# Forming expert gates in six blocks of 56 tokens, with a new split of the one-hot work between VectorE, ScalarE and GpSimd

**Profile.** One profiled execution on the slowest core, in us unless ns is written; L12 is line 12 of the kernel. 1 busy time (PEld: TensorE's weight loads), 2 busy tenths in 40 slices (PEclk: granted clock), 3 DMA queues, 4 the chain that ended last, 5 costly groups with the idle time before them and its releaser, 6 DMA issues. The chain is left out here.

```text
span 3764.9 us, 45574 instructions
## 1 busy us (share of the span) xinstructions
PE 3582.5 (95%) x15346; PEld 2492.5 (66%) x15346; DVE 2693.7 (72%) x5705; ACT 628.5 (17%) x1536; POOL 1905.1 (51%) x1593
## 2 busy tenths in 40 slices
PE   7999997899999999999989999879999999999998
PEld 3445576777776777767655456777777777777765
DVE  4424598897878777777665356998888787777677
ACT  3212216510000000000021231282000000000000
POOL 0011019866666566666501100597567665666662
PEclk9999999999999999999989999999999999999999
DMA  9711206999999999999951012199999999999997
GB/s 396 298 59 53 101 26 105 264 406 408 408 408 408 401 408 408 408 408 408 373 188 40 28 69 85 40 155 356 406 408 409 408 408 400 408 408 408 408 408 269
DMA packets 496520, 1116.54 MB, mean 297 GB/s; under 512 B 201360, under 2 KB 240400, under 8 KB 495104
## 3 DMA queue, kind: packets, MB, share of 16 engines
q0 software_dynamic: 175104, 637.61, 42.6%
q1 hardware_dynamic: 316768, 463.63, 35.7%
q10 hardware_dynamic: 4512, 13.76, 1.0%
HBM read 1068.68 MB, written 46.12 MB: 296 GB/s over the span
## 5 line engine op out<-in xcount | busy, mean ns | idle before, releaser
L1509 PE MATMUL ps<-big,y_nat 128*128 128x336 f32 x4096 | 1199.3, 446 | 4.4 <-ACT gates_area L1617 3.1
L1509 PEld LDWEIGHTS ps<-big,y_nat 128*128 128x128 f32 x4096 | 774.3, 190 | 337.2 <-ACT big L1594 3.4
L2110 POOL DMA_INDIRECT big<-in_peer_u,gates_area x608 | 765.9, 1260 | 404.4 <-DVE kn_area L1896 238.8
L2121 POOL DMA_INDIRECT big<-in_peer_v,gates_area x608 | 712.6, 1172 | 435.4 <-DVE big L1914 305.6
L1914 DVE SCALAR_TENSOR_TENSOR big<-big,kn_area 128x1024 f32<-128x1024 f32 x608 | 784.5, 1290 | 197.3 <-DMA big<-in_peer_v,gates_area 189.7
L1896 DVE CUSTOM_DVE_ANT_0 big<-big,y_nat 128x1024 f32<-128x1024 f32 x608 | 741.1, 1225 | 152.2 <-DMA big<-in_peer_u,gates_area 150.0
L1624 ACT ACTIVATE gates_area<-ps 128x336 f32<-128x336 f32 x256 | 115.1, 450 | 1813.5 <-PE ps L1509 1813.4
L1522 PEld LDWEIGHTS ps<-gates_area,y_nat 128*128 128x128 f32 x2048 | 369.3, 193 | 64.8 <-issue 64.6
L1522 PEld LDWEIGHTS ps<-gates_area,big 128*128 128x128 f32 x2048 | 363.7, 190 | 61.2 <-issue 61.2
L1522 PE MATMUL ps<-gates_area,y_nat 128*128 128x208 f32 x2048 | 386.0, 342 | 0.0
L1522 PE MATMUL ps<-gates_area,big 128*128 128x208 f32 x2048 | 381.0, 339 | 0.0
(11 more groups left out here) (294 smaller groups left out, 3316.9 us busy)
## 6 DMA issues: line engine op xcount, KB each, us to landing
y_nat<-in_peer_ut SPq DMA_DIRECT2D x256, 512.0 KB, 7.5
y_nat<-in_peer_v SPq DMA_DIRECT2D x128, 512.0 KB, 7.9
big<-in_peer_v SPq DMA_DIRECT2D x128, 512.0 KB, 7.7
big<-in_w_mod SPq DMA_DIRECT2D x24, 2048.0 KB, 14.5
expert_gates<-big SPq DMA_DIRECT2D x8, 4096.0 KB, 22.1
gates_area<-expert_gates SPq DMA_DIRECT2D x128, 136.0 KB, 6.3
kn_area<-expert_gates SPq DMA_DIRECT2D x128, 136.0 KB
big<-in_w_in SPq DMA_DIRECT2D x8, 2048.0 KB, 15.4
```

The costliest lines, as they stand in the source:

```text
L1509: last = pe.matmul(ps[:, 6 + par, 0:NX], u_s[par][:, k, :], h_t[:, k, X0:ND], start=(k == 0), stop=(k == KD - 1))
L2110: pool.indirect_dma_start(out=u_ring[:, k % USLOTS, :], out_offset=None, in_=io["peer_u"][:, :], in_offset=bass.IndirectOffsetOnAxis(ap=ro ...
L2121: pool.indirect_dma_start(out=v_ring[:, k % VSLOTS, :], out_offset=None, in_=io["peer_v"][:, :], in_offset=bass.IndirectOffsetOnAxis(ap=ro ...
```

**Old kernel.**

| what | value |
|---|---|
| time, median of 3 runs | 3768.51 us (3765.38 to 3775.24) |
| the profiled execution's own time / its span | 3766.68 us / 3764.9 us |
| busy in the span | PE 95%, VectorE (DVE) 72%, GpSimd (POOL) 51%, ScalarE (ACT) 17% |
| gates stage of layer 1 | about 606 to 716 us, 42 groups |
| matmuls of one group (L1500) | 2.02 us |
| evacuation of one group (L1594) | 1.02 us |
| GpSimd TENSOR_SCALAR 128x640, outside this stage (L943) | 1.82 us |
| dense stage of layer 1, 724 to 1886 us | PE busy 1145.16 of 1162 us |
| PE waits for the weighing (L1884) in 720 to 1886 us | 16.4 us in 14 waits |

**Reference program.**

```python
def peer(h, w_pq, sub_keys, expert_u, expert_v):
    ...
    best, pos = lax.top_k(cand.reshape(T, PEER_HEADS, -1), PEER_TOPK)
    idx = jnp.take_along_axis(cand_idx.reshape(T, PEER_HEADS, -1), pos, axis=-1)
    gate = jax.nn.softmax(best, axis=-1).astype(h.dtype)
    def block(args):
        tb, ib, gb = args
        act = jax.nn.gelu(jnp.einsum('td,thkd->thk', tb, expert_u[ib]))
        return jnp.einsum('thk,thkd->td', gb * act, expert_v[ib])
    ...
```

**Change tried.** VectorE makes all eight tokens of `hot1` and `hot2` unscaled, in one operation each, and reads the indices from PSUM, where the transposes left them. ScalarE scales 4 or 3 of the eight `hot1` tokens, GpSimd the others in one in-place multiplication that waits for VectorE's `hot1`. The gates are kept in six blocks of 56 tokens, of which five are stored, with two values of j side by side in DRAM. The dense stage loads gates for two j at once. ScalarE no longer copies the kept tokens into the loaded tile; VectorE weighs with two operations, one for the 280 loaded tokens, one for the 56 kept. Small tiles change places in SBUF.

```diff
-KEPT = P // 2
+BLOCKS = 6
+KEPT = NX // BLOCKS
 GW = NX - KEPT
+BY_BLOCK = KEPT // OCT
-BY_SCALAR = (4, 5, 4, 5)
-BY_POOL = (2, 2, 2, 1)
+BY_SCALAR = (4, 3, 4, 3)
...
+            def gate_pair(sp, q, place):
+                sp.dma_start(g_s[place], gate_dram[bass.ds(q, 1)].rearrange("a p t -> p (a t)")).then_inc(s_gs[place], 16)
...
+                    def store(b):
+                        sp.wait_ge(s_fe, BY_BLOCK * (b + 1))
+                        sp.dma_start(gate_dram[:, :, 2 * KEPT * b:2 * KEPT * (b + 1)].rearrange("q p t -> p q t"),
+                                     gate_s[b % 2].rearrange("p (q s) t -> p q (s t)", s=2)).then_inc(s_gst[b % 2], 16)
...
# ScalarE
-                        act.wait_ge(s_oh, up_to(n, BY_VECTOR) + 1)
+                        act.wait_ge(s_oh, 2 * n + 1)
...
-                    def kept(j, par):
-                        if j >= 2:
-                            act.wait_ge(s_h, j - 1)
-                        act.activation(g_s[par][:, GW:NX], gate_s[1][:, j, :], ACT.Copy).then_inc(s_ge, 1)
...
# VectorE
-                        some = BY_SCALAR[n % 4]
-                        dve.tensor_tensor(hot1[:, n % HOTS, 0:some, :], iota_k[:, :].unsqueeze(1).broadcast_to([P, some, N_KEYS]),
-                                          choice_t[:, i % 2, OCT * g:OCT * g + some].unsqueeze(2).broadcast_to([P, some, N_KEYS]),
-                                          ALU.is_equal).then_inc(s_oh, 1)
-                        dve.tensor_tensor(hot2[:, n % HOTS, :, :], iota_k[:, :].unsqueeze(1).broadcast_to([P, OCT, N_KEYS]),
-                                          choice_t[:, i % 2, P + OCT * g:P + OCT * (g + 1)].unsqueeze(2).broadcast_to([P, OCT, N_KEYS]),
-                                          ALU.is_equal).then_inc(s_oh, 1)
-                        for tt in range(some, OCT - BY_POOL[n % 4]):
-                            t = OCT * g + tt
-                            dve.tensor_scalar(hot1[:, n % HOTS, tt, :], iota_k[:, :], choice_t[:, i % 2, t:t + 1],
-                                              choice_t[:, i % 2, 2 * P + t:2 * P + t + 1], ALU.is_equal, ALU.mult).then_inc(s_oh, 1)
+                        wide = [P, OCT, N_KEYS]
+                        for q, hot in enumerate((hot1, hot2)):
+                            dve.tensor_tensor(hot[:, n % HOTS, :, :], iota_k[:, :].unsqueeze(1).broadcast_to(wide),
+                                              ps[:, 6 + i % 2, q * P + OCT * g:q * P + OCT * (g + 1)].unsqueeze(2).broadcast_to(wide),
+                                              ALU.is_equal).then_inc(s_oh, 1)
...
-                        dve.tensor_tensor(h_s[par], gelu_s[par], g_s[par], ALU.mult).then_inc(s_h, 1)
+                        dve.tensor_tensor(by_block(h_s[par]), by_block(gelu_s[par]),
+                                          g_s[j // 2 % 2].rearrange("p (b s t) -> p b s t", s=2, t=KEPT)[:, :, par, :], ALU.mult)
+                        dve.tensor_tensor(h_s[par][:, GW:NX], gelu_s[par][:, GW:NX], gate_s[1][:, j, :], ALU.mult).then_inc(s_h, 1)
...
# GpSimd
-                        if n >= HOTS:
-                            pool.wait_ge(s_f, n + 1 - HOTS)
-                        for tt in range(OCT - BY_POOL[n % 4], OCT):
-                            t = OCT * g + tt
-                            pool.tensor_scalar(hot1[:, n % HOTS, tt, :], iota_k[:, :], choice_t[:, i % 2, t:t + 1],
-                                               choice_t[:, i % 2, 2 * P + t:2 * P + t + 1], ALU.is_equal, ALU.mult).then_inc(s_oh2, 1)
+                        some = BY_SCALAR[n % 4]
+                        rest = hot1[:, n % HOTS, some:OCT, :]
+                        pool.wait_ge(s_oh, 2 * n + 1)
+                        pool.tensor_tensor(rest, rest, choice_t[:, i % 2, 2 * P + OCT * g + some:2 * P + OCT * (g + 1)].unsqueeze(2)
+                                           .broadcast_to([P, OCT - some, N_KEYS]), ALU.mult).then_inc(s_oh2, 1)
```

More of the change, by code:

```diff
@@ L67, in up_to @@
     return sum(share[m % 4] for m in range(n))
-BY_VECTOR = [2 + OCT - BY_SCALAR[m] - BY_POOL[m] for m in range(4)]
 def gathered_done(j):
@@ L164, in build @@
         gate_rows = nc.dram_tensor("gate_rows", (2 * DEPTH, 2 * D), F32, kind="Internal").ap()
-        gate_dram = nc.dram_tensor("expert_gates", (N_KEYS, P, GW), F32, kind="Internal").ap()
+        gate_dram = nc.dram_tensor("expert_gates", (N_KEYS // 2, P, 2 * GW), F32, kind="Internal").ap()
         late_rows = nc.dram_tensor("late_rows", (2, P, D), F32, kind="Internal").ap()
@@ L259, in build @@
         eq_4 = wgate_flat
-        u_ring = carve(big, 5120, USLOTS, D)
+        u_ring = [big[:, 5120 + n * D:5120 + (n + 1) * D] for n in range(USLOTS - 1)] + [big[:, 19456:20480]]
         v_ring = carve(big, 21504, VSLOTS, D)
@@ L268, in build @@
         h_s = [gates_area[:, 2560 + n * NX:2560 + (n + 1) * NX] for n in (2, 3)]
[L269 to L273, removed]
+        g_s = [big[:, 20480:20480 + 2 * GW], gates_area[:, 2560 + 4 * NX:2560 + 4 * NX + 2 * GW]]
+        part_idx = carve(kn_area, 2048, 1, P // PARTS, dt=U32)
+        part_gate = carve(kn_area, 2048 + P // PARTS, 1, P // PARTS)
+        a_idx = kn_area[:, 2048 + 2 * P // PARTS:2048 + 2 * P // PARTS + XA].bitcast(U32)
+        a_gate = kn_area[:, 2048 + 2 * P // PARTS + XA:2048 + 2 * P // PARTS + 2 * XA]
         y_turned = carve(big, 5120, KD, 2 * P)
@@ L1327, in stream @@
                 return (lambda: sp.dma_start(u_s[par], io["peer_ut"][e].rearrange("a p (k e) -> p (a k) e", e=P)).then_inc(s_us[par], 16),
-                        lambda: sp.dma_start(g_s[par][:, 0:GW], gate_dram[bass.ds(j, 1)].rearrange("a p t -> p (a t)")).then_inc(s_gs[par], 16),
                         lambda: sp.dma_start(v_s[par], io["peer_v"].rearrange("(e p) d -> e p d", p=P)[e].rearrange("a p d -> p (a d)")).then_inc(s_vs[par], 16))
@@ L1334, in _ @@
                     mix_sync(sp)
[L1335 to L1342, removed]
+                    u0, v0 = stream(sp, 0, 0)
+                    u1, v1 = stream(sp, 1, 1)
+                    def store(b):
+                        sp.wait_ge(s_fe, BY_BLOCK * (b + 1))
+                        sp.dma_start(gate_dram[:, :, 2 * KEPT * b:2 * KEPT * (b + 1)].rearrange("q p t -> p q t"),
+                                     gate_s[b % 2].rearrange("p (q s) t -> p q (s t)", s=2)).then_inc(s_gst[b % 2], 16)
                     def scores_of(j, par, past):
-                        u, g, _ = stream(sp, j, par)
                         sp.wait_ge(s_a, past)
-                        u()
-                        sp.wait_ge(s_h, past)
-                        g()
+                        stream(sp, j, par)[0]()
                     def values_of(j, par, past):
                         sp.wait_ge(s_g2, past)
-                        stream(sp, j, par)[2]()
+                        stream(sp, j, par)[1]()
                     sp.wait_ge(s_nat, NG + 1)
@@ L1384, in _, with gates_of @@
                     sp.dma_start(a_gate, share_gate.rearrange("t (s r) -> (t s) r", r=XA)).then_inc(s_qd, 16)
[L1385 to L1394, removed]
+                    for b in range(BLOCKS - 1):
+                        store(b)
+                    sp.wait_ge(s_gst[0], 16 * 3)
+                    sp.wait_ge(s_gst[1], 16 * 2)
+                    gate_pair(sp, 0, 0)
+                    gate_pair(sp, 1, 1)
                     sp.wait_ge(s_sbe, 2 * PH + 1)
                     v0()
+                    def gates_of(q, place):
+                        sp.wait_ge(s_h, 2 * q - 2)
+                        gate_pair(sp, q, place)
                     scores_of(2, 0, 1)
[L1398 to L1401, removed]
+                    with sp.Fori(0, N_KEYS // 4 - 1) as m:
+                        for n in range(4):
+                            scores_of(3 + 4 * m + n, 1 - n % 2, 2 + 4 * m + n)
+                            if n % 2 == 0:
+                                gates_of(2 + 2 * m + n // 2, n // 2)
+                            values_of(2 + 4 * m + n, n % 2, 1 + 4 * m + n)
                     scores_of(N_KEYS - 1, 1, N_KEYS - 2)
@@ L1493, in _ @@
                             choices(i + 1)
-                        pe.wait_ge(s_oh, up_to(n + 1, BY_VECTOR))
+                        pe.wait_ge(s_oh, 2 * n + 2)
                         pe.wait_ge(s_am, up_to(n + 1, BY_SCALAR))
-                        pe.wait_ge(s_oh2, up_to(n + 1, BY_POOL))
+                        pe.wait_ge(s_oh2, n + 1)
                         if n >= 2:
@@ L1506, in scores @@
                         pe.wait_ge(s_us[par], u_count)
-                        pe.wait_ge(s_ge, free)
+                        if free is not None:
+                            pe.wait_ge(s_ge, free)
                         for k in range(KD):
@@ L1530, in _ @@
                     pe.wait_ge(s_fe, GROUPS)
-                    scores(0, 16, 1)
-                    scores(1, 16, 2)
+                    scores(0, 16, None)
+                    scores(1, 16, None)
```

(47 more changed lines are left out.)

**Predicted.** The prediction took VectorE to bound the changed gates stage at 2.36 us a group. Gains of 23 us in 84 groups and 4 us in first groups, less 3 us in weighing, made about 24 us: 3744 us, range 3731 to 3758.

**Outcome.** Run time went down by 1.1%.

The changed kernel takes 3726.72 us (median of 4 runs, 3724.6 to 3728.08) against 3769.4 us before: a ratio of 0.9886, 95% interval 0.9874 to 0.9898.

The account below looks back on a forecast made before the run.

Parts of the forecast that it names:

- GpSimd and VectorE set the pace before, VectorE alone after: Gates stage: both engines set the pace at 2.67 us a group; after the change VectorE, needing 2.28 us, is the bound.
- 2.36 us a group: Gates stage: VectorE's 2.28 us with waits between nearly even engines; 0.27 us gained in each of 84 groups, 23 us.
- The first group comes 2 us sooner in each layer: Start of the gates stage, where TensorE waited 5.6 us on GpSimd: some 2 us sooner in each layer, 4 us gained.
- The dense stage loses 3 us: Dense stage, bound by TensorE: split weighing adds perhaps 0.15 us to VectorE a step, some 3 us lost where TensorE waits.
- The way to a slower kernel: Gates stage: VectorE holds off GpSimd's multiplication, 2.85 us a group, about 3783 us; slower by over 0.3%: chance 0.08.

**Why the prediction was wrong.**

**What failed.** Two terms of the sum were mis-sized, both the same way: the pace of the gates stage, forecast as 2.36 us for a group of eight tokens and measured as 2.29 us, which is 8 us in all; and the dense stage, forecast to lose 3 us, which came out 6 us shorter. And two things on which the sum rested were taken without a reason: that VectorE's hold on GpSimd would end, and that the stores of the gates would keep up.

**What caused the gain.** Two things, and each is needed. The indices in PSUM free GpSimd from VectorE: with the indices put back into SBUF the changed kernel took 3808.86 us, 82 us more and 1.0% more than the kernel before. And the stores in pieces of 448 bytes keep up with the faster engines: with pieces of 224 bytes it took 3774.83 us, 48 us more, as ScalarE waited 17.0 us in the first layer's gates stage for buffers that were still being stored. Against the kernel before, PSUM indices with nothing else changed gained 13 us, the new split with PSUM indices in the old blocks 18 us, the new blocks with the old split 6 us, and all together 43 us (40 against the later executions of the kernel before, with which the other three are compared). What the new split adds to PSUM indices and larger pieces was not run. An estimate from stretches in which no store is waited for: with PSUM indices and the old split two groups took 4.70 us, in the changed kernel VectorE makes two in 4.52 us, so 0.09 us a group, some 8 us in 84 groups.

**GpSimd and VectorE set the pace before, VectorE alone after: right.** GpSimd's share fell from a full 112 us of operations to 48 us in layer 1, and VectorE's operations follow each other every 1.13 us without a gap, where 1.14 us was forecast.

**2.36 us a group: wrong in size.** The forecast took VectorE's 2.28 us and added 0.08 us for waits between engines that are nearly even. The one-hot matmuls took 96.14 us for 42 groups, 2.29 us each, where they had taken 111.38 us, 2.65 us each. So 0.36 us a group were gained and not 0.27 us: 31 us in 84 groups and not 23. VectorE alone sets this pace: its two operations, started 1.13 us apart on average, make 2.26 us, and the rest is the stage's two ends. That the 0.08 us for waits did not come may be owed to GpSimd, whose multiplication took 1.04 or 1.26 us, 1.15 us on average, and not the 1.6 us taken from a multiplication in another stage; no run tests this.

**The first group comes 2 us sooner in each layer: right.** TensorE's first one-hot matmul came 2.4 us sooner after the transposes that end the choice of experts.

**The dense stage loses 3 us: wrong.** It was 6 us shorter between the two profiles. The forecast had TensorE wait longer for the weighing of the experts by their gates, which VectorE now does in two operations. TensorE's wait for it stayed at 37 us, though the weighing itself grew from 0.51 to 0.66 us: the split fell into slack. From the first dense matmul to the first product 9.14 us pass where it was 9.99 us, and 0.63 us of that had been TensorE's wait for ScalarE's copy of the kept gates, which is gone; that is 1.7 us in two layers. The other 4 us or so stay open. With the new blocks and loads but the old split the two dense stages were 8 us shorter than before, with the new ones and the indices in SBUF 1 us, and kernels with an unchanged dense stage differ by up to 6 us.

**The way to a slower kernel: right about the hold, but no reason was given why it would end.** The forecast saw that much of GpSimd's 1.53 us for 128 elements in this stage must be waiting on VectorE, over 1 us by its estimate. Its sum took GpSimd's new multiplication without any hold and said nothing of the operand that ends it, so that this came true is in part luck. The indices in PSUM end it: with these and nothing else changed, the old operation took 0.81 us, so the hold was 0.72 us. For the case in which the hold stays, the forecast gave 2.85 us a group, 0.05 us above its two terms of 1.6 and 1.2 us, and 3783 us. With the indices in SBUF that case took 3.23 us a group and 3809 us, as VectorE is held in its turn: its mean operation went from 1.21 to 1.69 us. The Trainium skill, "SBUF — State Buffer", section "Who interferes with whom", says that a VectorE instruction with two inputs in SBUF contends with a GpSimd instruction that reads SBUF, and that one with at most one such input, outside VectorE's 2-port modes, does not. The traces agree: 1.95 us against 1.04 us for the same multiplication of 512 elements.

**What the forecast left out: the stores.** It said that the loads of gates become larger and nothing of the stores in the gates stage. Stores in 612 to 700 us, first of the kernel before, then of the changed one (count, KB each, median us to landing):

```profile
expert_gates<-big SPq DMA_DIRECT2D x4, 4096.0 KB, 22.2
```

```profile
expert_gates<-big SPq DMA_DIRECT2D x5, 3584.0 KB, 16.1
```

Before, eight groups took about 21 us and a store 22.2 us: the stores were about as slow as the engines, and ScalarE waited for none of them only because the engines were slow too. With faster engines and the kernel before's pieces of 256 bytes it did wait in layer 1, 4.1 us with PSUM indices alone and 7.3 us with the new split, and the gates stage took about 110 us a layer in both runs, where the change took 100 us. So the forecast pace could be reached only because the change also makes the stored pieces larger, which the forecast did not count on. The room is still small: the changed kernel issues a store every 15.5 us, and each lands after 16.1 us. The Trainium skill, "DMA: Bandwidth & Descriptors", section "Specifications", gives 512 bytes as the least transfer for the full rate. All the pieces here are smaller, and the rates from 626 to 700 us agree in direction: 187 GB/s with pieces of 224 bytes, 244 GB/s with 448.

**The range was too narrow.** The two missed terms, 8 us for the pace and 9 us for the dense stage, lie on the same side, and the lower end of the range was 13 us below the forecast.

**What to carry to other kernels.**

Where GpSimd's operations are much longer than their size explains, look at what VectorE runs beside them: moving one operand of VectorE's instruction to PSUM can free GpSimd without any change to the work, as it took an operation here from 1.53 to 0.81 us. Before an engine stage is made faster, compare the time to landing of the stores that free its buffers with the time in which the next buffers will be filled; a store that just keeps up, here 22.2 us against 21 us, need show in no wait of the engines that fill the buffers, and takes the gain once they are faster. When a change has two parts, run each alone: here the split gave 18 us and the blocks 6 us, and both together 43 us.

**What the hardware showed that was not expected.**

- The hold between VectorE and GpSimd costs both sides. With all indices in SBUF, VectorE's one-hots took 1.69 us on average and GpSimd's 1.95 or 2.17 us; with the indices in PSUM 1.21 us and 1.04 or 1.26 us.
- Broadcasting an operand from PSUM cost VectorE nothing: 1210 ns for 1024 elements, where it was 1213 ns from SBUF.
- Doubling the stored pieces from 224 to 448 bytes took the rate from 187 GB/s to 244 GB/s while stores ran, and a kernel of 3.8 ms from 3774.83 to 3726.72 us.
- A wait for a store costs more than the wait. After TensorE had stood nearly idle for 6 us, its granted clock was 0.57 for the next 6.4 us, and its matmuls took 6.41 us where the same number took 3.81 us.
